# Modulation of both layers computed in 48 pieces inside layer 0's first stage

**Trace summary.** How to read it: one execution, slowest core, us unless ns; L and a number is a source line. 1 busy time by engine, 2 the same in 40 slices (tenths; PEclk the granted TensorE clock), 3 DMA queues, 4 the chain that set the end, 5 groups by cost and what they waited for, 6 DMA issues and landing times. The chain is left out here.

```text
span 3993.9 us, 65156 instructions; the slowest of 8 cores (3963.8 to 3993.9 us)
## 1 busy us (share of the span) xinstructions
PE 3593.8 (90%) x22322; PEld 1809.5 (45%) x22322; DVE 1723.6 (43%) x2931; ACT 1394.7 (35%) x2551; POOL 287.4 (7%) x440
## 2 busy tenths in 40 slices
PE   5968888888858999999999969996779999999998
PEld 1234555555533444444444444444544444444443
DVE  0024666666643333333333214557843333333332
ACT  0025666565532223222222215654632222222221
POOL 0031000000020000000000012224300000000000
PEclk9979999999978999999999989998889999999999
DMA  9941333332347346443644463226583544355432
GB/s 238 287 124 59 78 69 69 68 69 48 56 96 195 116 117 180 128 128 104 179 137 122 106 158 90 81 87 182 117 230 83 166 128 138 89 152 146 130 105 74
DMA packets 558688, 492.27 MB, mean 123 GB/s; under 512 B 35738, under 2 KB 488730, under 8 KB 556700
## 3 DMA queue, kind: packets, MB, share of 16 engines
q1 hardware_dynamic: 541956, 437.21, 37.5%
q0 software_dynamic: 16416, 50.90, 7.8%
HBM read 461.24 MB, written 100.76 MB: 141 GB/s over the span
## 5 line engine op out<-in xcount | busy, mean ns | idle before, releaser
L82 PE MATMUL pb<-t 128*128 128x512 bf16 (+3 forms) x10472 | 2319.8, 379 | 136.0 <-DMA t<-ada_w 47.8
L82 PEld LDWEIGHTS pb<-t 128*128 128x128 bf16 (+1 forms) x10472 | 1009.9, 98 | 1334.0 <-issue 329.7
L1044 PE MATMUL pb<-t 128*128 128x512 bf16 x2904 | 629.6, 379 | 0.0
L1193 DVE TENSOR_TENSOR t<-t,pb 128x512 bf16<-128x512 f32 (+1 forms) x374 | 249.8, 671 | 788.5 <-PE pb L82 779.9
L1111 ACT ACTIVATE t<-pb 128x512 f32<-128x512 f32 (+1 forms) x374 | 217.4, 585 | 912.9 <-PE pb L82 912.4
L1134 DVE TENSOR_TENSOR t<-pb,t 128x512 f32<-128x512 f32 x264 | 182.7, 692 | 612.9 <-PE pb L1044 444.7
L1044 PEld LDWEIGHTS pb<-t 128*128 128x128 bf16 x2904 | 284.2, 98 | 342.3
L646 ACT ACTIVATE t<-pb,t 128x896 bf16<-128x896 f32 (+2 forms) x272 | 261.9, 963 | 348.9 <-DVE t L745 342.5
L1060 ACT ACTIVATE t<-t 128x1024 bf16<-128x1024 f32 x132 | 138.9, 1053 | 628.3 <-DVE t L1136 628.2
L745 DVE TENSOR_REDUCE t<-pb 128x1 f32<-128x896 f32 (+2 forms) x272 | 281.2, 1034 | 118.1 <-PE pb L532 113.1
L752 DVE COPY t<-pb 128x896 bf16<-128x896 bf16 (+2 forms) x272 | 161.1, 592 | 145.6 <-PE pb L541 105.8
(11 more groups left out here) (166 smaller groups left out, 2495.3 us busy)
## 6 DMA issues: line engine op xcount, KB each, us to landing
t<-WG SPq DMA_DIRECT2D x374, 512.0 KB, 5.7
t<-ada_w SPq DMA_DIRECT2D x24, 2048.0 KB, 12.1
t<-x SPq DMA_DIRECT2D x64, 512.0 KB, 8.3
XS<-t SPq DMA_DIRECT2D x34, 512.0 KB, 9.1
t<-MIX SPq DMA_DIRECT2D x16, 1024.0 KB, 8.4
t<-XS SPq DMA_DIRECT2D x32, 512.0 KB, 9.1
out<-t SPq DMA_DIRECT2D x32, 512.0 KB, 8.5
WG<-ffn_wg POOLq DMA_DIRECT2D x16, 704.0 KB, 6.7
```

The source lines that it names most:

```text
L82: r = pe.matmul(out, lhsT=ls[i], rhs=rs[i], start=(i == 0), stop=(i == n - 1))
L1044: r = e.matmul(od(i), lhsT=aT[:, jj, b * 128:(b + 1) * 128], rhs=(wda[:, jj, :] if jj < 12 else wdb[:, jj - 12, :])[:, h * 512:(h + 1) * 512],
L1193: e.tensor_tensor(out=aT[:, jj, :n], in0=sgs[g % 2][:, :n], in1=bank(K, 2 * (g % 2) + 1)[:, :n], op=ALU.mult).then_inc(*s_at.up())
```

**Timings so far.**

| | before |
|---|---|
| time, median of 3 | 4006.52 us |
| profiled execution: time / span | 3995.42 us / 3993.9 us |
| TensorE matmul busy | 3593.8 us (90%) |
| VectorE busy | 1723.6 us (43%) |
| ScalarE busy | 1394.7 us (35%) |
| idle time of TensorE ahead of its matmuls put down to loads of `ada_w` | 47.8 us |

**Task.**

```python
for i in range(2):
    mod   = silu(c)     @ ada_w[i] + ada_b[i]      # 1024 -> 6 * 1024, float32
    mod_c = silu(c_ctx) @ ada_w[i] + ada_b[i]
    sh_m, sc_m, g_m, sh_f, sc_f, g_f = split(mod, 6)
    h = rmsnorm(x, norm_mix_w[i]) * (1 + sc_m) + sh_m
    y = ab_mixer(h, hc) if i == 0 else cd_mixer(h, hc)   # layer 0: chunk gating | 2-D attention
    x = x + g_m * y
    x = x + g_f * swiglu(rmsnorm(x, norm_ffn_w[i]) * (1 + sc_f) + sh_f)
```

**Modification.**

`phase_mod` is gone. Its work is cut into 48 pieces of 256 columns of `ada_w` (1 MB each), 24 a layer, which are items of `phaseM0`. Eight (layer 0's first shift and scale) stand ahead of the first norm's `F` item, 26 are spread over the slots of the following windows, and 14 stand every third slot in the last window. A piece is two items. `MD` multiplies eight 128-row chunks with a stationary operand of 32 columns (two used, the rest zero), chunk kc into the 32 partitions of column group kc % 4, and VectorE copies the bank. `MT`, one slot later, multiplies the copied rows with a 0/1 selector, which adds the four groups and puts the result on partitions; VectorE adds the bias. Gates are stored per piece by two small transfers. The first eight pieces load into buffers that the attention uses later; the other 40 share one. The projection weights are now loaded after the seventh piece has landed. Some double buffers became single, squares go to buffers written later anyway, and the bias table comes in 10 chunks of 512 instead of 8 of 640.

```diff
-def phase_mod(K):
-...
+def mod_piece(g):
+    l, c0 = divmod(256 * g, 6144)
+    return l, c0, c0 // 1024, c0 % 1024 // 128
+def m0_pieces(tau):
+    at = {1: (2, 7, 12), 2: (2, 7, 12), 9: tuple(range(0, 42, 3))}
+    n = [len(at.get(t, (3, 11, 30) if t % 3 else (3, 11, 20, 30))) for t in range(1, tau)]
+    return at.get(tau, (3, 11, 30) if tau % 3 else (3, 11, 20, 30)), 8 + sum(n)
 def m0_slots():
...
+        if tau >= 1:
+            at_g, g0 = m0_pieces(tau)
+            for i, o in enumerate(at_g):
+                put(o, ("MD", g0 + i))
+                put(o + 1, ("MT", g0 + i))
...
-    out.append((None, [("X", 0, 0), ("X", 0, 1), ("XR", 0), ("XH", 0, 0), ("XH", 0, 1), ("F", 0, 0)]))
+    out.append((None, [("X", 0, 0), ("X", 0, 1), ("XR", 0), ("XH", 0, 0), ("XH", 0, 1)] + [(kind, g) for g in range(8) for kind in ("MD", "MT")] + [("F", 0, 0)]))
 def phaseM0(K):
...
-        otk, oTs = p.bufs(2, [128, 512], BF16), p.bufs(2, [128, 4, 128], BF16)
+        otk, oTs = p.buf([128, 512], BF16), p.buf([128, 4, 128], BF16)
+        awn = p.buf([128, 8, 256], F32)
+        awf = [big[:, i * 4096:(i + 1) * 4096].bitcast(F32).rearrange("p (k n) -> p k n", k=8) for i in range(7)]
...
         def sync(e):
+            for g in range(2, 8):
+                load_mod(g)
             for b in range(4):
                 load_x(1, b)
+            for kc in range(KC):
+                e.wait_ge(*K.s_win[kc].landed(1))
+            load_mod(8)
+            for c in range(10):
+                if c >= 2:
+                    e.wait_ge(*s_bl.at(c - 1))
+                e.dma_start(out=est[c % 2][:, :], in_=K.inp["nabq"][:, c * 512:(c + 1) * 512]).then_inc(*s_be[c % 2].dma())
...
+                    if it[0] == "MD" and 8 <= it[1] < 47:
+                        e.wait_ge(*s_mm.at(info[it][1]))
+                        load_mod(it[1] + 1)
+                    if it[0] == "MT" and mod_piece(it[1])[2] in (2, 5):
+                        e.wait_ge(*s_md.at(info[it][2]))
+                        store_gate(it[1])
...
         def gpsimd(e):
+            e.wait_ge(*s_hg[6].landed(1))
+            for kc in range(KC):
+                e.dma_start(out=K.R1[:, kc * 2560:(kc + 1) * 2560], in_=K.inp["ab_w_in"][kc * 128:(kc + 1) * 128, :]).then_inc(*K.s_win[kc].dma())
...
         def tensor(e):
+                elif kind == "MD":
+                    g, m = it[1], info[it][0]
+                    released(e, m - 2)
...
+                    w = awf[g] if g < 8 else awn
+                    for kc in range(KC):
+                        q = 32 * (kc % 4)
+                        r = e.matmul(mb(m)[q:q + 32, 0:256], lhsT=csil[:, kc, :], rhs=w[:, kc, :], start=(kc < 4), stop=(kc >= 4))
+                    r.then_inc(*s_mm.up())
+                elif kind == "MT":
+                    g, m = it[1], info[it][0]
+                    released(e, m - 2)
+                    e.wait_ge(*s_md.at(info["MD", g][2]))
...
+                    for c in range(2):
+                        r = e.matmul(mb(m)[:, 2 * c:2 * c + 2], lhsT=rows[:, c * 128:(c + 1) * 128], rhs=sel[:, :], start=True, stop=True)
+                    r.then_inc(*s_mm.up())
...
         def vector(e):
+                elif kind == "MD":
...
+                    e.wait_ge(*s_mm.at(d))
+                    e.tensor_copy(out=rows[:, :], in_=mb(m)[:, 0:256]).then_inc(*s_md.up())
...
-            phase_mod(K)
             phaseM0(K)
```

More of the change, by code:

```diff
@@ L90, in mk @@
         return es.enter_context(nc.sbuf_tensor(name, list(shape), dt))
-    K.ident, K.ident_bf = mk("ident_f", [128, 128], F32), mk("ident_b", [128, 128], BF16)
+    K.ident_bf = mk("ident_b", [128, 128], BF16)
     K.ones_bf, K.epsc = mk("ones_b", [128, 128], BF16), mk("epsc", [128, 1], F32)
@@ L312, in m0_counts @@
                 m += 2
-            elif it[0] in ("K", "V", "GT"):
+            elif it[0] in ("K", "V", "GT", "MD", "MT"):
                 cd, d = cd + 1, d + 1
@@ L343, in phaseM0 @@
         sguw, nwbc = p.buf([128, 4, 128], BF16), p.buf([128, 512], F32)
-        grow, gbias, ones64 = p.buf([64, 512], F32), p.buf([64, 512], BF16), p.buf([64, 128], BF16)
+        gbias, ones64 = p.buf([64, 512], BF16), p.buf([64, 128], BF16)
         bhi, blo, ehi, elo = p.buf([128, 8, 640], BF16), p.buf([128, 8, 640], BF16), p.bufs(2, [128, 512], BF16), p.bufs(2, [128, 512], BF16)
[L346 to L349, removed]
+        est = p.bufs(2, [128, 512], F32)
+        big = p.buf([128, 28672], BF16)
+        qT, kT = [big[:, i * 7168:(i + 1) * 7168].rearrange("p (c t) -> p c t", c=4) for i in range(2)], big[:, 14336:21504].rearrange("p (c t) -> p c t", c=4)
+        vS = big[:, 21504:28672].rearrange("p (b n) -> p b n", b=14)
+        xins, hns = p.bufs(4, [128, 1024], F32), p.bufs(4, [128, 1024], BF16)
         xss, xrs, gss, grs = (p.buf([128, 4], F32) for _ in range(4))
         hT, us, aos = p.buf([128, 8, 512], BF16), p.buf([128, 4, 512], F32), p.buf([128, 4, 512], BF16)
-        gvs, vns, gqj = p.buf([128, 4, 512], F32), p.bufs(4, [128, 512], BF16), p.buf([128, 512], BF16)
+        gvs, vns = p.buf([128, 4, 512], F32), p.bufs(4, [128, 512], BF16)
+        grow = gvs[:, 3, :]
         mns = p.bufs(2, [128, 1], F32)
@@ L355, in phaseM0 @@
         rsum, rinv = p.bufs(2, [128, 8], F32), p.buf([128, 8], F32)
-        otk, oTs = p.bufs(2, [128, 512], BF16), p.bufs(2, [128, 4, 128], BF16)
+        otk, oTs = p.buf([128, 512], BF16), p.buf([128, 4, 128], BF16)
+        cs, csil, sel, adb, nw = p.buf([128, 8, 2], F32), p.buf([128, 8, 32], F32), p.buf([128, 2], F32), p.bufs(2, [128, 48], F32), p.bufs(4, [128, 8], F32)
+        rows, tsc, gat = p.buf([128, 256], F32), p.buf([128, 2, 2], F32), p.bufs(2, [128, 16, 2], F32)
+        awn = p.buf([128, 8, 256], F32)
+        awf = [big[:, i * 4096:(i + 1) * 4096].bitcast(F32).rearrange("p (k n) -> p k n", k=8) for i in range(7)]
+        awf.append(us[:, :, :].rearrange("p c (h n) -> p (c h) n", h=2))
+        s_cs, s_id, s_idb, s_sm, s_hg, s_aw = p.sem("cs"), p.sem("id"), p.sem("idb", True), p.sem("sm"), p.ring("hg", 8), p.sem("aw")
+        s_zero, s_silu, s_sel, s_sc = p.sem("zero"), p.sem("silu"), p.sem("sel"), p.sem("sc")
         s_sgw, s_nw, s_gb = p.sem("sgw", True), p.sem("nw"), p.ring("gb", 2)
-        s_bi, s_be, s_x, s_cv = p.ring("bi", 2), p.ring("be", 2), p.ring("x", 4), p.sem("cv", True)
+        s_be, s_x, s_cv = p.ring("be", 2), p.ring("x", 4), p.sem("cv", True)
         s_bh, s_bl, s_eh, s_el = p.sem("bh"), p.sem("bl"), p.sem("eh"), p.sem("el")
@@ L365, in phaseM0 @@
         s_os, s_as = p.ring("os", 2), p.sem("as")
+        s_mr = p.sem("mr")
         ptp, ob = bank(K, 4).bitcast(BF16), bank(K, 5)
@@ L424, in gn_index, with tile_of, front_done, gate_done @@
             return hn_index(tau, b)
+        def tile_of(j):
+            return (0, j) if j < 2 else (1 + (j - 2) // 4, (j - 2) % 4)
+        def front_done(j):
+            tau, b = tile_of(j)
+            return info["F", tau, b // 2][1]
+        def gate_done(j):
+            tau, b = tile_of(j)
+            return info["GT", tau, b][1]
         def sync(e):
@@ L438, in load_edge, with load_mod @@
                     e.wait_ge(*s_el.at(n - 1))
+                else:
+                    e.wait_ge(*s_bl.at(9 + n))
                 e.dma_start(out=est[n % 2][:, :], in_=K.inp["nabe"][edge[i], h]).then_inc(*s_be[n % 2].dma())
+            def load_mod(g):
+                l, c0, _, _ = mod_piece(g)
+                src = K.inp["ada_w"][l].rearrange("(kc p) n -> p kc n", p=128)[:, :, c0:c0 + 256]
+                if g < 8:
+                    e.dma_start(out=awf[g], in_=src).then_inc(*s_hg[g].dma())
+                else:
+                    e.dma_start(out=awn[:, :, :], in_=src).then_inc(*s_aw.dma())
@@ new lines, in store_gate @@
+            def store_gate(g):
+                l, c0, part, cc = mod_piece(g)
+                at = 8 * (part // 3) + cc
+                for j in range(2):
+                    e.dma_start(out=K.MR[l][j, c0:c0 + 256].rearrange("(c p) -> p c", p=128), in_=gat[l][:, at:at + 2, j],
+                                allow_slow_non_contiguous=True).then_inc(*s_mr.dma())
+            e.dma_start(out=cs[:, :, :], in_=K.inp["csT"]).then_inc(*s_cs.dma())
+            e.dma_start(out=rows[:, 0:128], in_=K.inp["ident"]).then_inc(*s_id.dma())
@@ L440, in sync @@
             for b in range(2):
                 load_x(0, b)
+            for g in range(2):
+                load_mod(g)
             for i in range(2):
                 e.dma_start(out=grow[32 * i:32 * i + 1, :], in_=K.inp["sgub"][0:1, :]).then_inc(*s_gb[i].dma())
-            e.dma_start(out=nwbc[:, :], in_=K.inp["sgu_nw_bc"]).then_inc(*s_nw.dma())
+            for l in range(2):
+                e.dma_start(out=adb[l][:, :], in_=K.inp["ada_bT"][l]).then_inc(*s_sm.dma())
+                e.dma_start(out=nw[2 * l][:, :], in_=K.inp["nmw"][l]).then_inc(*s_sm.dma())
```

(133 more changed lines are left out.)

**Outcome.** The kernel now needs 5.4% more time.

The changed kernel is slower: the ratio to the kernel before is 1.0539 (95% interval 1.0517 to 1.0561), 4209.89 us in the profiled execution against 3995.42 us.

The account below looks back on a forecast made before the run. The prediction took loads as the bound until the first projection, then mostly TensorE. Its terms, -169 + 50 + 30 = -89 us from about 4000 us, gave 3912 us, range 3865 to 3970.

Parts of the forecast that it names:

- The start 169 us earlier: Before the first K projection: with eight 1 MB pieces ahead of it, it should start near 80 us, 169 us earlier.
- 50 us for 26 pieces: Inside the stage before the last stretch: 26 pieces cost 60 us, of which TensorE's idle time takes about 10.
- 30 us for the last 14: Last stretch: 14 dense pieces cost 32 us of matmuls; idle time partly used, one buffer adds waits; 30 us taken.
- idle time: TensorE within the stage, 68 us in 600: should take about 10 us of the cost of the 26 pieces.
- The column groups overlap: A piece's 16 instructions on TensorE: four column groups run together, 1.6 us estimated against 3.5 us one after another.
- weight loads as the pace: A piece's 16 instructions on TensorE: weight loads set the pace of the overlapping column groups, at an estimated 1.6 us.
- Storing gates in small runs should stay off the path: Gate stores inside the stage: claimed to stay off the path, with no term in the sum.
- The named danger: Inside the stage: no column group overlap (168 us) and 4 us load waits for the last 14 pieces; about 4055 us; slower 0.04.

**Why the prediction was wrong.**

The prediction was 3912 us, from a start 169 us earlier, 80 us given back by the 40 pieces inside the stage, and no cost for storing the gates. Measured: 4209.89 us. The main cause is the gate stores. Each of the 32 writes 1 KB as 256 runs of 4 bytes that lie side by side in memory and come from 128 partitions. With each store written as one run, from a constant tile, the kernel took 3897.21 to 3902.57 us, a ratio of 0.9774 (0.9746 to 0.9802) to the kernel before. So the small runs cost some 310 us, 19 us for each of the 16 pairs (a pair stores the latent and the context gates of one piece). With the runs kept but moved 512 bytes apart it took 3910.75 us.

- **The start 169 us earlier: right.** The first K projection moved from 248.70 to 80.97 us, 168 us. Its parts fit too: TensorE began the eighth piece at 43.23 us, where the loads were forecast to end at 44 us, and the projection weights ended the wait at 80.97 us, forecast 79 us.
- **50 us for 26 pieces and 30 us for the last 14: near, by two misses that partly cancel.** From the first to the last softmax exponential the kernel before takes 891.3 us and the changed one with one-run stores 982.6 us, 91 us more against 80 forecast. Both kernels have 272 exponentials, and the last stretch begins at the 225th, which starts at 1050.01 us before and at 933.67 us with one-run stores: the stage had grown by 59 us up to there and grew by 33 us behind it, 10.4 us of which is one wait for a piece load. But the pieces were cheaper than priced: the 40 kept TensorE busy for 48.6 + 21.9 = 70.5 us, 1.76 us each, where 2.3 us were forecast. As the stage grew by 91 us all the same, idle time did not take any of it on balance, and some 20 us came on top. At a granted clock of 1.00 the 16 instructions of a piece take 1.07 us and the four small ones 0.50 us, as this timeline of the changed kernel shows; at 0.50, at 189 us, the 16 take 1.94 us. (The pieces ahead of the projection took 1.93 us each although the profile's row has 1.00 there; why is open.)

```profile
164.03 1.07 PE L620 MATMUL pb<-t 128*32 128x256 f32 x16
...
168.78 0.50 PE L629 MATMUL pb<-t 128*128 128x2 f32 x4
```

- **The column groups overlap: right; weight loads as the pace: not seen.** Sixteen instructions that last 376 ns or more each fit in 1.07 us, where 1.6 us were estimated; one after another at the 0.22 us estimated from the old 512-column form they would take 3.5 us. The weight loads were busy for 0.42 of the 1.07 us. The Trainium skill, "TensorEngine Tiling (Array Packing)", section "Theoretical Speedup", gives up to four times for a dimension of at most 32. These numbers come to 3.3 times, an estimate because no 256-column instruction of the old form was run; so far the trace agrees.
- **"Storing gates in small runs should stay off the path": this step failed.** It put the stores at nothing and gave no reason; by the sum they were to cost 0, and they cost some 310 us. Nobody in the stage waits for them, but other transfers slow down after them: after the second pair, 4096-byte packets that otherwise take 159 ns took 1.3 to 5.5 us on average for some 30 us. Through them the stall reached waits that name other things: 159.4 us of waits for bias tables and 88.7 us for piece loads. Without the stores' small runs these are 49.1 and 12.0 us.
- **The named danger was the wrong one.** It was column groups that do not overlap and pieces that wait for their loads. The column groups overlap, and with the piece buffer loaded only once the kernel still took 4167.07 us, so with the stores in place the reloads are worth 43 us.

What it is about the stores was narrowed further. Storing 128 runs of 8 bytes in place of 256 of 4 gave 4017.57 us. The runs 512 bytes apart are as many as in the changed kernel, and of 4 bytes too, so small runs by themselves cost little. The same runs side by side again, in rows of 1 KB one behind the other, gave 4026.19 us, and the kernel before with only such stores added grew by 124 us. Side-by-side placement is therefore shown as the cause of about 115 to 124 us. The rest, about 184 us, comes when the same runs go to the gate tensor, where a piece's two rows lie 24 KB apart; that this distance is the reason, and not another property of that tensor, was not tried. That the memory works on pieces larger than 4 bytes, so that writes of several DMA engines into one such piece queue up, fits all runs but is argued, not shown.

The Trainium skill, "DMA: Bandwidth & Descriptors", section "Rules for kernel authors", says that a strided last dimension becomes one descriptor for each element, and should be made contiguous. The trace agrees on the first: 512 packets of 4 bytes a pair. The same page of the Trainium skill, section "Specifications", says that below 512 bytes a transfer is a read-modify-write. By that rule alone the runs 512 bytes apart should be as dear as those side by side, and they were not: 3910.75 against 4026.19 us.

**What to carry to other kernels.**

A store that nobody waits for is not free: ask how many runs it breaks into and whether runs written by different partitions lie side by side (4 bytes apart they cost, 512 bytes apart they did not). When values lie across partitions and must become one row, turn them on chip and write one run, or write them apart and let the reader gather. Neither was built here with the real gates: the run that took 3897.21 us wrote a constant tile, so the price of turning or gathering is open. And when a trace shows a high DMA share at a low rate, or waits on several unrelated loads that begin together, look for the small store issued just before.

**What the runs showed of the hardware.**

- 512 writes of 4 bytes, done in the records at 9 ns each and mostly within 1 to 4 us, slowed other transfers for some 30 us after their last record (second pair). In the whole stage one packet took up to 16.6 us on the load and store queue, 26.2 us on GpSimd's (3.8 us before) and 12.7 us on the instruction queue (1.9 us before).
- The same number of 4-byte writes 512 bytes apart did nothing of the kind: 6 packets over 1.5 us in the stage, against 182 side by side in one place and 445 in another.
- Four column groups of 32 ran a piece's 16 float32 instructions of 256 columns in 1.07 us at a granted clock of 1.00, weight loads included: 3.3 times the rate estimated from the 512-column form before (84.71 us for 192).
